# Layer 0 mixer: another order of the input products, a gated tile kept in SBUF, a table of convolution taps, layer norm between half products

**Profiler page.** One profiled execution on the slowest core, in us unless ns is written; L12 is line 12 of the kernel. 1 busy time (PEld: TensorE's weight loads), 2 busy tenths in 40 slices (PEclk: granted clock), 3 DMA queues, 4 the chain that ended last, 5 costly groups with the idle time before them and its releaser, 6 DMA issues.

```text
span 3004.3 us, 33585 instructions
## 1 busy us (share of the span) xinstructions
PE 2750.9 (92%) x13796; PEld 2202.1 (73%) x13796; DVE 1176.9 (39%) x2007; ACT 1016.7 (34%) x1585; POOL 830.3 (28%) x359
## 2 busy tenths in 40 slices
PE   5996999999999889999999899978789999799996
PEld 4884878888888755678887677866555588588885
DVE  4785243223233456342323245234445311441423
ACT  3112233223122336343323355322344322343422
POOL 1220232222222210234444322301111144244442
PEclk9997999999999989999999899877789999899998
DMA  6323233233211210122222211210100033222221
GB/s 235 106 98 106 92 120 127 91 113 134 84 59 55 70 36 1 56 79 99 91 97 98 92 63 52 75 63 29 45 29 25 32 98 112 71 100 98 98 96 65
DMA packets 72281, 247.04 MB, mean 82 GB/s; under 512 B 8128, under 2 KB 8640, under 8 KB 72128
## 3 DMA queue, kind: packets, MB, share of 16 engines
q1 hardware_dynamic: 54464, 189.98, 18.8%
q10 hardware_dynamic: 17664, 54.90, 5.3%
HBM read 240.66 MB, written 4.19 MB: 82 GB/s over the span
## 4 chain that ended last, share of the span: by engine, by line
PE 85%; DVE 8%; ACT 4%; DMA 2%; issue 1%; DVEq 0%; ACTq 0%
PE psum L574 21%; PE psum L575 21%; PE psum L576 21%; PE psum L705 2%; PE psum L653 2%; PE psum L791 1%; PE psum L604 1%; PE psum L605 1%; PE psum L606 1%; PE psum L811 1%; PE psum L1066 1%; PE psum L801 1%; PE psum L623 1%; PE psum L617 1%; PE psum L693 1%
## 5 line engine op out<-in xcount | busy, mean ns | idle before, releaser
L2427 POOL TENSOR_TENSOR w_lo<-w_raw,w_hi 128x1024 fp32r<-128x1024 f32 (+2 forms) x355 | 830.1, 2342 | 2141.3 <-ACT w_hi L1117 2141.3
L574 PE MATMUL psum<-h_hi,w_hi 128*128 128x512 f32 (+1 forms) x2128 | 794.0, 373 | 8.1 <-DVE psum L1941 8.1
L575 PE MATMUL psum<-h_lo,w_hi 128*128 128x512 f32 (+1 forms) x2128 | 782.4, 368 | 0.0
L576 PE MATMUL psum<-h_hi,w_lo 128*128 128x512 f32 (+1 forms) x2128 | 781.7, 367 | 0.0
L1806 DVE SCALAR_TENSOR_TENSOR scratch<-psum,params,scratch 128x511 f32<-128x511 f32 (+3 forms) x416 | 277.3, 686 | 558.0 <-ACT scratch L1190 514.5
L574 PEld LDWEIGHTS psum<-h_hi,w_hi 128*128 128x128 f32 x2128 | 404.8, 190 | 91.1 <-issue 14.3
L1117 ACT CAST w_hi<-w_raw 128x1024 fp32r<-128x1024 f32 (+2 forms) x355 | 358.0, 1010 | 329.8 <-PE psum L576 246.5
L575 PEld LDWEIGHTS psum<-h_lo,w_hi 128*128 128x128 f32 x2128 | 404.8, 190 | 66.6 <-issue 1.9
L576 PEld LDWEIGHTS psum<-h_hi,w_lo 128*128 128x128 f32 x2128 | 404.1, 190 | 66.7
L574 PE MATMUL psum<-g_hi,w_hi 128*128 128x512 f32 (+1 forms) x704 | 257.8, 366 | 7.2 <-DVE g_lo L1830 7.2
L575 PE MATMUL psum<-g_lo,w_hi 128*128 128x512 f32 (+1 forms) x704 | 257.3, 365 | 0.0
(11 more groups left out here) (342 smaller groups left out, 3353.2 us busy)
## 6 DMA issues: line engine op xcount, KB each, us to landing
w_raw<-in_up SPq DMA_DIRECT2D x132, 512.0 KB, 3.6
mod_ring<-in_mod ACTq DMA_DIRECT2D x80, 512.0 KB, 4.5
w_raw<-in_down SPq DMA_DIRECT2D x48, 512.0 KB, 3.7
w_raw<-in_gate SPq DMA_DIRECT2D x24, 512.0 KB, 3.6
w_raw<-in_in_ab SPq DMA_DIRECT2D x20, 512.0 KB, 3.6
w_raw<-in_down_end SPq DMA_DIRECT2D x24, 384.0 KB, 2.9
mod_first<-in_mod SPq DMA_DIRECT2D x16, 512.0 KB, 15.1
w_raw<-in_xbc SPq DMA_DIRECT2D x16, 512.0 KB, 3.6
```

Of the source, the lines that this page charges most:

```text
L574: T.matmul(to, hi[:, k, :], a_hi, start=k == 0, stop=False)
L575: T.matmul(to, hi[:, k, :], a_lo, start=False, stop=False)
L576: ins = T.matmul(to, lo[:, k, :], a_hi, start=False, stop=k == kt - 1)
L2427: G.tensor_tensor(w_lo[q][:, 0:size], raw[i % NRAW][:, 0:size], f32(w_hi[q][:, 0:size]), ALU.subtract).then_inc(*weight_lo.tick(i))
```

**Timings so far.**

| what | value |
|---|---|
| time, median of 3 runs | 3002.03 us (3001.91 to 3007.91) |
| profiled execution, its own time | 3005.8 us |
| span of the profile | 3004.3 us |
| TensorE (PE) busy | 2750.9 us, 92% |
| VectorE (DVE) busy | 1176.9 us, 39% |
| ScalarE (ACT) busy | 1016.7 us, 34% |
| TensorE busy from 225 to 250 us | 15.66 of 25 us, granted clock 0.85 |
| TensorE busy from 250 to 275 us | 14.41 of 25 us, granted clock 0.64 |
| TensorE busy from 275 to 300 us | 22.07 of 25 us, granted clock 0.89 |

**Reference program.**

```python
def conv_mixers(h, w_in, conv_a, conv_b, conv_b_bias, ln_g, ln_b, w_out):
    p = h @ w_in                                   # 1024 -> 5 * 512
    g_b, g_c, u_a, v_b, gate_b = jnp.split(p, [...], axis=-1)
    y_a = g_b * dwconv(g_c * u_a, conv_a)          # 3 taps
    u = v_b * jax.nn.sigmoid(gate_b)
    u = dwconv(u, conv_b) + conv_b_bias            # 31 taps
    y_b = jax.nn.silu(layernorm(u, ln_g, ln_b))
    return jnp.concatenate([y_a, y_b], axis=-1) @ w_out
```

**Change tried.** The long tiles run one ahead of the short ones, gate half first. For t > 0 the gated tile goes to the SBUF tensor `upad`, and ScalarE copies it to the padded row when the taps of the tile before are done. A table says how many taps VectorE runs before each of its other steps. Half products of two output tiles stand between the mean and the variance, and the steps of modulation are placed anew. Cut to its core:

```diff
-    IN_ORDER = tuple((kind, t) for t in range(4) for kind in ("long", "short"))
+    IN_ORDER = (("long", 0), ("long", 1), ("short", 0), ("long", 2), ("short", 1), ("long", 3), ("short", 2), ("short", 3))
+    TAPS_BEFORE = {("u", 1): 15, ("gc", 0): 16, ("side", 0): 0, ("y", 0): 4, ("lo", 0): 1,
+                   ("u", 2): 14, ("gc", 1): 14, ("side", 1): 1, ("y", 1): 5, ("lo", 1): 1,
+                   ("u", 3): 14, ("gc", 2): 14, ("side", 2): 1, ("y", 2): 5, ("lo", 2): 1,
+                   ("gc", 3): 15, ("side", 3): 1, ("y", 3): 2, ("lo", 3): 0}
...
# TensorE
-                pair_product((("in_ab", 12), ("in_ab", 16)), h, SEG_BOTH)
+                pair_product((("in_ab", 16), ("in_ab", 12)), h, SEG_BOTH)
                 continue
-            for idx in (12 + t, 16 + t) if kind == "long" else (4 + t, 8 + t, t):
+            for idx in (16 + t, 12 + t) if kind == "long" else (4 + t, 8 + t, t):
...
-        steps(mod_work, 4)
+        begun = []
+        def begin_out(m):
+            begun.append((take(("out_ab", m), 2), *piece("out_ab", m)))
+            half_product(begun[m], ya, 0, SEG_BOTH)
+        begin_out(0)
+        begin_out(1)
         mean_of_channels("ln_var", upad, lambda t: squared["ln", t])
         steps(mod_work, 3)
         banks.only(0, 6)
-        begun = []
-        for m in range(NHALF):
-            begun.append((take(("out_ab", m), 2), *piece("out_ab", m)))
-            half_product(begun[m], ya, 0, SEG_BOTH)
+        begin_out(2)
+        steps(mod_work, 3)
         for m in range(NHALF):
             half_product(begun[m], yb, 4, SEG_BOTH).then_inc(*product_done.tick(("out_ab", m)))
         for m in range(NHALF, KD):
             product("out_ab", m, ya + yb, SEG_BOTH, take(("out_ab", m), 2))
-            steps(mod_work)
+            steps(mod_work, 2 if m == NHALF else 1)
...
# ScalarE (in gated_sums, and VectorE's add_gated alike)
-                    steps(work)
+                    steps(work, 2 if m == NHALF else 1)
...
+        def pad_u(t):
+            act.wait_ge(*gated["u", t])
+            act.wait_ge(*tapped["conv_b", t - 1])
+            for who, (t0, n, shift) in enumerate(u_cols):
+                S.copy(u_padded[:, t0 + shift:t0 + shift + n], upad[:, t, t0:t0 + n]
+                       ).then_inc(*evacuated.tick(("u", t) if who else ("u", t, 0)))
...
# ScalarE, short_mixer(t): pad_u(t + 1) after the copy of g_c for t = 1, 2; after the centre tap for t = 0
...
         for t in range(4):
-            steps(mod_work)
             act.wait_ge(*combined["centred", t])
...
-        steps(mod_work, 3)
-        casts("out_ab", 0)
+        steps(mod_work, 6)
         for t in range(4):
             act.wait_ge(*normed["ln", t])
...
# VectorE
         def long_convolution(t):
+            if t:
+                dve.wait_ge(*evacuated["u", t])
...
+            if t:
+                V.tensor_tensor(upad[:, t, 0:TALL], ps(("in_ab", 12 + t), 2)[:, 0:TALL], scratch[4], ALU.mult
+                                ).then_inc(*gated.tick(("u", t), bank=("in_ab", 12 + t)))
+                return
...
+        taps = itertools.chain(*(long_convolution(t) for t in range(4)))
...
# VectorE, short_mixer(t): steps(taps, TAPS_BEFORE["gc" | "side" | "y" | "lo", t]) ahead of each step
# (before: 12 after the gate, 0, 3, 3 and 2, and the rest of the 31 ahead of the next gate)
...
-            steps(mod_work)

         dve.wait_ge(*rooted["ln"])
         V.reciprocal(rstd, rstd).then_inc(*inverted.tick("ln"))
-        steps(mod_work, 3)
+        steps(mod_work, 6)
```

More of the change, by code:

```diff
@@ L3 @@
+import itertools
 import numpy as np
@@ L1261, in scalar_program @@
         steps(mod_work, 9)
-        casts("in_ab", 12)
+        casts(*pieces[0])
         for q in (MOD_FIRST, MOD_FIRST + 1):
@@ L1269, in long_gate @@
         def long_gate(t):
-            casts("in_ab", 12 + t)
             casts("in_ab", 16 + t)
@@ L1276, in long_gate @@
                          ).then_inc(*evacuated.tick(("gate_b", t), bank=("in_ab", 16 + t)))
+            casts("in_ab", 12 + t)
+        def pad_u(t):
[4 more added lines that the diff above has]
+                       ).then_inc(*evacuated.tick(("u", t) if who else ("u", t, 0)))
         def short_mixer(t):
@@ L1285, in short_mixer @@
             steps(mod_work)
+            if t in (1, 2):
+                pad_u(t + 1)
             casts("in_ab", 8 + t)
@@ L1291, in short_mixer @@
                          scale=param("conv_a", 4 + t)).then_inc(*centred.tick(("conv_a", t)))
+            if t == 0:
+                pad_u(1)
             steps(mod_work)
@@ L1303, in scalar_program @@
                 short_mixer(t)
+        casts("out_ab", 0)
         for t in range(4):
-            steps(mod_work)
             act.wait_ge(*combined["centred", t])
@@ L1935, in long_gate, with short_mixer @@
             dve.wait_ge(*evacuated["gate_b", t])
[L1936 to L1939, removed]
+            if t:
+                V.tensor_tensor(upad[:, t, 0:TALL], ps(("in_ab", 12 + t), 2)[:, 0:TALL], scratch[4], ALU.mult
+                                ).then_inc(*gated.tick(("u", t), bank=("in_ab", 12 + t)))
+                return
+            dve.wait_ge(*cleared["u_padded"])
             for who, (t0, n, shift) in enumerate(u_cols):
-                V.tensor_tensor(u_padded[:, t0 + shift:t0 + shift + n], ps(("in_ab", 12 + t), 2)[:, t0:t0 + n],
+                V.tensor_tensor(u_padded[:, t0 + shift:t0 + shift + n], ps(("in_ab", 12), 2)[:, t0:t0 + n],
                                 scratch[4][:, t0:t0 + n], ALU.mult
[L1943 to L1947, removed]
+                                ).then_inc(*gated.tick(("u", 0) if who else ("u", 0, 0),
+                                                       bank=("in_ab", 12) if who else None))
+            dve.wait_ge(*gated["u", 0])
+        taps = itertools.chain(*(long_convolution(t) for t in range(4)))
+        def short_mixer(t):
             ca = scratch[2 + t % 2]
             u, y = (ps(("in_ab", i), 2)[:, 0:TALL] for i in (8 + t, t))
+            steps(taps, TAPS_BEFORE["gc", t])
             dve.wait_ge(*evacuated["g_c", t])
@@ L1953, in short_mixer @@
             steps(mod_work)
-            steps(taps, 3)
+            steps(taps, TAPS_BEFORE["side", t])
             side_taps(("conv_a", t), u, SEG_BOTH, [param("conv_a", n * 4 + t) for n in range(3)], [1, 0, -1], ca,
@@ L1957, in short_mixer @@
             steps(mod_work)
-            steps(taps, 3)
+            steps(taps, TAPS_BEFORE["y", t])
             dve.wait_ge(*product_done["in_ab", t])
@@ L1961, in short_mixer @@
             V.tensor_tensor(y, ca, y, ALU.mult).then_inc(*gated.tick(("ya", t)))
-            steps(taps, 2)
+            steps(taps, TAPS_BEFORE["lo", t])
             dve.wait_ge(*hi_made["ya", t])
@@ L1966, in short_mixer @@
             steps(mod_work)
-        taps = iter(())
         for kind, t in IN_ORDER:
             if kind == "long":
-                for _ in taps:
-                    pass
+                if t:
+                    steps(taps, TAPS_BEFORE["u", t])
                 long_gate(t)
-                taps = long_convolution(t)
-                steps(taps, 12)
-            else:
-                short_mixer(t, taps)
-        for _ in taps:
-            pass
+            else:
+                short_mixer(t)
         dve.wait_ge(*mean_made["ln_mean"])
```

**After the run.** Change in run time: -0.38%.

| | before | after |
|---|---|---|
| time, median | 3002.03 us (2998.26 to 3007.91, 6 runs) | 2994.20 us (2989.40 to 2998.34, 6 runs) |
| ratio to before, 95% interval | | 0.9962 (0.9950 to 0.9975) |
| profiled execution, its own time | 3005.8 us | 2998.34 us |
| span of the profile | 3004.3 us | 2996.9 us |

The kernel is faster by 7.8 us on the medians; the ratio's interval is 7.5 to 15 us, and its middle, 0.9962, is 11.4 us. The profiled execution of the changed kernel is the slowest of its six, and the one of the kernel before lies above its median too. Where the two traces part is told by three moments of the span: the mean over channels begins 25.75 us sooner than in the earlier trace rows, the third half product's sum comes 17.98 us sooner than in the earlier trace rows, and the mixer ends (the norm of the next stage begins to sum on TensorE) 10.50 us sooner.

What follows compares the result with a forecast made beforehand. TensorE was taken to set the time until the last input product, VectorE after it. A start 23 us earlier, less 2 and 6 us, gave 15 us gained: 2987 us, range 2979 to 2997, chance of faster 0.87.

Steps and rivals of the forecast that it cites:

- That the first sum over channels would start 23 us sooner: Up to the last input product: bank waits (8.1 us) and the wait for unfinished taps (15.0 us) go; mean starts near 232.
- The holes that VectorE had to spare before: VectorE's idle time in front of short tiles: 8.1 us per tile, room for all taps ahead of the last product.
- That from there to the third half product's sum nothing would be won, 2 us lost, 61 us in all: Mean's start to third half product's sum: squares hidden, but six modulation steps come first; 61 us against 58.9, 2 lost.
- That two steps behind the fourth product would put a ring load of about 6 us in the open: Behind the fourth output product: two modulation steps, issued after sum and square, expose another ring load, about 6 us lost.
- The sum: Whole change: 23 us earlier start, less 2 and 6 us lost in the tail, 15 us gained.
- The way in which it would have ended slower: VectorE's taps still end at 255.7 us, through padded-row waits or a table out of step: 3010 us; slower had chance 0.04.

**Why the prediction was right, and where it was mis-sized.**

The main cause: the change holds a gain and a loss. With the new order of tiles, the gated tile kept in SBUF and the table of taps alone the kernel took 2973.23 us, 29.5 us less than before; with the new tail alone (half products between mean and variance, six modulation steps ahead of the normalised tiles, two behind the fourth output product) it took 3021.54 us, 18.8 us more. Together they gave 2994.20 us against 3002.03.

- **That the first sum over channels would start 23 us sooner** (8.1 us of bank waits and 15.0 us of taps): right in mechanism. It starts at 229.94 instead of 255.69 us, 25.75 sooner. Neither wait is left among TensorE's waits, VectorE's hole in front of a short tile shrank from 5.28 to 0.60 us, and its waits for ScalarE's copy into the padded row cost 1.0 us each, twice. The holes that VectorE had to spare before, put at 8.1 us per tile, are 8.0 in the trace (5.28 and 2.76 us). Of the 2.65 us beyond the two waits some 1.7 are clock: before, TensorE's granted clock was 0.50 from 68.7 to 72.1 us, right behind its first wait for a bank, and after the change it was 1.00 from 60 to 75 us.
- **That from there to the third half product's sum nothing would be won, 2 us lost, 61 us in all:** of the two losses, both put too small, the one that was furthest off. It took 66.63 us (229.94 to 296.57) against 58.86 before, 7.8 lost. The named parts were there: the squares were hidden (the variance begins at 243.59 us, as soon as the half products in front of it end), and there were two ring loads of 4.5 us, and the four tiles' norm, SiLU and rounding behind them, 9.6 us from 274.86 to 284.46. Around them TensorE spends 9.7 us in each of the two groups of three steps (248.75 to 258.42, 265.09 to 274.76). The half product between the groups ran at a granted clock of 0.63 and took 6.7 us (258.42 to 265.09), while the two in front of the variance, at 1.00, took 8.4 us together (235.21 to 243.59). The prediction does not spell out the rest of its 61 us, so which of these it had too small stays open. What costs the time is shown: VectorE had its reciprocal done at 254.68 us and could normalise only at 274.86, behind the second group. With that group moved behind the half products, the third sum came 52.2 us after the mean's start instead of 66.6, and the kernel took 2981.97 us, 12.2 less than the change.
- **That two steps behind the fourth product would put a ring load of about 6 us in the open:** right, with 7.5 us for the whole instead (17.02 from the fourth to the fifth sum, 9.54 with the double step moved two products later). TensorE stood 4.15 us for the load. The second pair's own time, 1.07 us at full clock, and about 2.3 us for work at the lower clock right behind the wait (an estimate, worked out in the last section) make up the rest.
- **The sum:** 25.75 - 7.8 - 7.5 gives 10.5 us, which is what the trace has at the mixer's end (353.46 against 363.96 us). The forecast was 15, the medians have 7.8, inside the range of 2979 to 2997 us. There is luck in that: the tail cost 15.3 us where 8 were forecast, and the earlier start, 2.75 us better than forecast, made up a part of it.
- **The way in which it would have ended slower** needed VectorE's taps still to end at 255.7 us. They ended at 226.06. The time that was feared for that case, 3010 us, was too low: the new tail alone, with the old order and the old taps, took 3021.54.

Behind the mixer's end the changed kernel loses another 2.6 us of its lead: a small addition for the modulation that VectorE runs at 466.70 us before runs at 458.83 us after, 7.9 us sooner, and at the end of the spans the lead is 7.4 us. The granted clock of the stages just behind the mixer was lower after the change: 0.61 from 350 to 360 and 0.71 from 360 to 370 us, where the kernel before had 0.83 from 360 to 370 and 0.83 from 370 to 380. The next norm's sums on TensorE, the first work there, took 2.69 us against 1.47. Whether the change or the chance of one execution set that clock is open.

Two runs won more in the time than in the mixer. The new order, kept tile and taps alone won 29.5 us on the medians and 27.0 at the mixer's end; its profiled execution, the slowest of four (2968.38 to 2978.57 us), was 27.2 us faster than that of the kernel before, so trace and time agree and the rest is spread of executions. The change with the double step moved two products later took 10.5 us less than the change, but its mixer ended only 5.7 us sooner. Its trace gains again far behind the edit: a stretch of a later stage that takes 272.3 us in the kernel before (1768.97 to 2041.28) and 274.3 in the changed one takes 265.8 us there (1752.19 to 2018.00), at a granted clock of 0.86 instead of 0.84. What set that clock is open, so only the mixer's part is shown to come from the moved step.

**What to carry to other kernels.**

Filler work that was put between an engine's steps is harmless only while its own waits are over before the engine's next step could start: before moving it in front of a dependent chain, look for the load inside it (here the second group of three steps held up a normalising that was ready some 20 us earlier), and keep two steps that use the same two-buffer ring a full product apart. A change that earns at one place and rearranges another should be timed in its halves, since a small net gain can be a large one and a loss. Where one engine is late at a single point, count its holes before that point first: 25.75 us came from a new order, a kept tile and a table of taps, and not from a faster operation (a tap took 1.08 us before and after).

**What the runs showed of the hardware.**

A short wait of TensorE costs more than itself. Windows of the changed kernel (each line has the stretch, its length, the busy time and count of TensorE's matmuls, its weight loads, VectorE, ScalarE and GpSimd, the granted clock, and the share and rate, in GB/s, of DMA):

```profile
250.00:275.00 25.00, 15.27 (x88) 10.17 (x88) 5.07 (x4) 2.45 (x3) 0.00 (x0) 0.70 0.51 167
275.00:300.00 25.00, 20.25 (x88) 16.03 (x89) 11.79 (x19) 12.59 (x14) 5.19 (x3) 0.75 0.11 35
...
310.00:320.00 10.00, 9.82 (x50) 6.87 (x47) 0.00 (x0) 1.53 (x2) 2.39 (x1) 0.77 0.49 169
```

and of the kernel with the double step later:

```profile
310.00:320.00 10.00, 10.00 (x67) 8.24 (x67) 2.01 (x3) 2.38 (x3) 2.37 (x2) 1.00 0.54 179
```

From 310 to 320 us TensorE is nearly always busy in both, but at 0.77 of its clock where it had just stood for the ring, and at 1.00 where it had not: (1 - 0.77) x 10 = 2.3 us of full-speed work lost, by this estimate, behind a wait of 4.15 us. Within that stretch of the changed kernel the granted clock is 0.50 from 310 to 314 us and 1.00 from 315 to 320. Just so the products with ones for the mean took 7.46 us in the kernel before, behind 15.0 us of standing, and 5.27 us in the changed one, where TensorE came straight from its products. The Trainium skill's page "TensorE: Matmul & The Clock Gate", section "Part 1: The HAM clock gate", says that "the default state is throttled, and activity releases the throttle", with 1.2 and 2.4 GHz as the two levels. The trace agrees: a granted clock between 0.5 and 1 is a mixture of the two over the stretch, and it sank where TensorE had stood.
